# Where VectorE takes the partial sum of a gate product: at the end of its step, or behind the next step's score shift

### What is the reference?

```python
g = jax.nn.sigmoid(gates.reshape(B, S, N_BRANCH, D_MODEL))     # gates: 4096 columns of h @ w_in
y_fox  = fox_attention(fq, fk, fv, ff + fox_f_bias[l])         # 4 heads of 64
hm     = mlstm_chunkwise(mq, mk, mv, mi, mf)                   # 4 heads of 64
y_swa  = swa_attention(sq, sk, sv, swa_sinks[l], swa_bias)     # 8 query heads, window 128
y_conv = short_conv_mixer(cu, cb, cc, conv_w[l])
```

### Which lines change?

`leave(q)` moves from the end of step s to step s+1, behind that step's shift. In steps whose successor is an mLSTM step there is no shift, and it stands first in the next step.

```diff
             for s in range(END + 1):
                 if s < N and kind_of(s) != "lstm":
                     shift(s)
+                if s - 1 in evac_at:
+                    leave(evac_at[s - 1])
                 if s + 1 < N and kind_of(s + 1) == "lstm":
                     mask(s + 1)
...
                 if s in conv_step:
                     convolve(*conv_step[s])
-                if s in evac_at:
-                    leave(evac_at[s])
                 if s in split_at:
                     low_part(split_at[s])
                 if s in swap_at:
```

### What does the profiler show before the change?

The page is one execution under the profiler, slowest core; times in us unless marked ns, Lnnn a source line. Parts: engine busy times, 40 slices in busy tenths (PEclk is TensorE's granted clock), DMA queues, the critical chain, the costliest instruction groups (busy, mean ns, idle before and its releaser), DMA issues. The chain is left out here.

```text
span 3208.0 us, 40647 instructions
## 1 busy us (share of the span) xinstructions
PE 3001.6 (94%) x14913; PEld 2468.9 (77%) x14913; DVE 1982.2 (62%) x2870; ACT 1569.2 (49%) x2491; POOL 491.1 (15%) x429
## 2 busy tenths in 40 slices
PE   7998999898969999959999999989999899999999
PEld 6766999686858878858777787768877778888887
DVE  4336888524668888863432444565576576666685
ACT  4225788533548888854521443344453432223443
POOL 0001210000133333220000010113300032222000
PEclk9999999899979999989999999989999999999999
DMA  3334221302168888761243334367764233333653
GB/s 113 85 122 124 60 60 31 112 22 105 66 235 296 296 288 299 248 211 64 79 133 114 110 97 111 106 213 207 210 229 155 77 87 99 107 115 120 228 159 112
DMA packets 298342, 457.62 MB, mean 143 GB/s; under 512 B 47768, under 2 KB 195295, under 8 KB 285475
## 3 DMA queue, kind: packets, MB, share of 16 engines
q1 hardware_dynamic: 273506, 409.62, 40.2%
q10 hardware_dynamic: 9088, 28.58, 2.3%
q0 software_dynamic: 15552, 16.82, 1.8%
HBM read 400.42 MB, written 117.93 MB: 162 GB/s over the span
## 5 line engine op out<-in xcount | busy, mean ns | idle before, releaser
L2866 DVE TENSOR_TENSOR moe_wgu_low<-moe_raw,moe_wgu_high 128x2048 fp32r<-128x2048 f32 x92 | 206.7, 2289 | 45.4 <-ACT moe_wgu_high L2802 37.9
L234 PE MATMUL ga_gate<-second_h_high,ga_ws_high 128*128 128x512 f32 x448 | 198.1, 442 | 15.4 <-DVE ga_ws_low L4182 13.3
L2802 ACT ACTIVATE moe_wgu_high<-moe_raw 128x2048 fp32r<-128x2048 f32 x92 | 171.2, 1909 | 20.2 <-ACT moe_y L2811 20.2
L236 PE MATMUL ga_gate<-second_h_high,ga_ws_low 128*128 128x512 f32 x448 | 180.1, 402 | 0.0
L235 PE MATMUL ga_gate<-second_h_low,ga_ws_high 128*128 128x512 f32 x448 | 179.6, 401 | 0.0
L234 PE MATMUL up_bank<-second_h_high,up_w_high 128*128 128x512 f32 x352 | 139.0, 395 | 8.9 <-DVE up_w_low L3529 7.3
L234 PE MATMUL pr_acc<-second_h_high,pr_ws_high 128*128 128x512 f32 x336 | 137.9, 410 | 8.7 <-DVE pr_stage L3248 5.5
L2971 POOL DMA_INDIRECT moe_rows<-scratch_ffn_rows,slot_of_block x47 | 110.9, 2359 | 225.3 <-PE moe_turned L2755 158.2
L236 PE MATMUL up_bank<-second_h_high,up_w_low 128*128 128x512 f32 x352 | 138.6, 394 | 0.0
L235 PE MATMUL up_bank<-second_h_low,up_w_high 128*128 128x512 f32 x352 | 138.5, 394 | 0.0
L236 PE MATMUL pr_acc<-second_h_high,pr_ws_low 128*128 128x512 f32 x336 | 131.6, 392 | 0.0
(11 more groups left out here) (672 smaller groups left out, 8618.7 us busy)
## 6 DMA issues: line engine op xcount, KB each, us to landing
moe_raw<-in_w_expert_gate_dram SPq DMA_DIRECT2D x32, 1024.0 KB, 5.1
moe_raw<-in_w_expert_up_dram SPq DMA_DIRECT2D x32, 1024.0 KB, 7.5
moe_raw_down<-in_w_expert_down_dram SPq DMA_DIRECT2D x32, 1024.0 KB, 5.8
scratch_gates<-ga_stage SPq DMA_DIRECT2D x96, 256.0 KB, 2.6
scratch_expert_rows<-moe_y ACTq DMA_DIRECT2D x46, 512.0 KB, 5.2
ga_w<-in_w_in_dram SPq DMA_DIRECT2D x92, 256.0 KB, 3.7
scratch_hidden<-X SPq DMA_DIRECT2D x77, 256.0 KB, 2.1
down_rows<-scratch_hidden SPq DMA_DIRECT2D x73, 256.0 KB, 3.2
```

Source lines behind the costliest of these rows:

```text
L234: nc.tensor.matmul(out, w[0], x[0], start=start, stop=False)
L236: return nc.tensor.matmul(out, w[1], x[0], start=False, stop=stop)
L2802: nc.scalar.activation(wgu[i % 2][0][:, :, m, :], raw[(2 * i + m) % RAW][:].rearrange("p (c n) -> p c n", n=FF), ACT.Copy).then_inc(up_hig ...
L2866: nc.vector.tensor_tensor(wgu[i % 2][1][:, :, m, :], raw[(2 * i + m) % RAW][:].rearrange("p (c n) -> p c n", n=FF), wgu[i % 2][0][:, :, m, ...
```

### How fast was the old version?

| | |
|---|---|
| median of 3 runs | 3215.96 us (3210.84 to 3216.62) |
| the profiled execution | 3209.79 us, its span 3208.0 us |
| TensorE busy | 3001.6 us, 94% |
| TensorE weight loads busy | 2468.9 us, 77% |
| VectorE busy | 1982.2 us, 62% |
| ScalarE busy | 1569.2 us, 49% |
| GpSimd busy | 491.1 us, 15% |
| `ga_stage<-ga_stage,ga_gate`, line 4208 | 96 times, mean 686 ns, 65.9 us |

### What was predicted before the run?

TensorE was taken to bound the stage, with 30 us idle. Terms 3.3 + 5.2 + 7.7 + 1.4 + 5.2 + 2.0 = 24.8 us gave 3234.6 or 3240.8 us by base, midway 3238 us; range 3221 to 3252 us.

### What happened to the run time?

The edit cost 0.9% of the run time.

The changed kernel takes **3241.68 us** (median of 7 runs, 3238.77 to 3254.61); the kernel before, now in 7 runs with the three from above among them, again has a median of 3215.96 us (3210.26 to 3231.73). The ratio is 1.009 (the two medians alone give 1.008), with a 95% interval of 1.0068 to 1.0112: slower by 0.9%. The forecast was 3238 us, in a range of 3221 to 3252 us, with slower at 0.88. The sum of 24.8 us came out at 26.3 us in the stage itself, and it did so with one term a quarter too small and another too large.

What follows compares the result with a forecast made beforehand.

Steps and rivals of the forecast that it cites:

- What bounds the kernel, and the direction: TensorE sets the stage's end; later sums on VectorE make it and SP's queue wait, so the kernel gets slower, chance 0.88.
- Term A: Fox steps: the sum, now behind the shift, ends too late for product q+2 in five places, 3.3 us.
- mLSTM steps, nothing: No shift stands between there, and the sum ends over 1 us ahead of product q+2: zero.
- Term D: Two convolution loads on SP go out later behind the stores of sums, and TensorE's gaps grow: 5.2 us.
- Term C: Exchange of token blocks: SP's loads behind late sums delay the score matmul, 7.7 us, plus 1.4 us at lower clock.
- term B: Window steps: sums end behind the shift, too late for the next product in fourteen places, 5.2 us.
- E: Other queues: partials reloaded and weight quarters loaded 2 to 3 us later in the second half, taken as 2 us.
- Bank rotation covers it: Rival: two banks leave all of product q+1 to take a sum in; about 3213 us, no change, chance 0.08.
- VectorE's freedom wins: Rival: low parts and shifts come 0.6 us earlier, gaps and shift waits shrink; 3206 us, chance 0.04.
- The exchange is cheap: Rival: TensorE has other work or the last block lands in time; exchange costs 1 or 2 us, 3230 us, chance 0.18.
- Late weights: Rival: each of 16 second-half passes loses 1 us to quarters GpSimd adds up too late; 3254 us, chance 0.08.
- Busy time per engine unchanged: Sign expected in the changed kernel's profile: each engine is busy as long as before, as no instruction is added or removed.

Runs made afterwards that it cites:

- keep_exchange: The changed kernel with sums 61, 62 and 63 back at the end of their step; ratio 1.006 to the kernel before, stage 587.75 us.
- low_first: The kernel before with each sum behind its step's low part, still ahead of the next shift; ratio 1.0014, stage 580.5 us.
- only_exchange: The kernel before with only sums 61, 62 and 63 moved behind the next shift; ratio 1.0036, stage 582.4 us.
- keep_both: The changed kernel with sums 57, 58, 61, 62, 63, 65 and 67 at the end of their step; ratio 1.0036 to the kernel before.
- before_sp: The kernel before with SP's block and convolution loads ahead of the store of their step's sum; ratio 0.9995, stage 567.9 us.
- before_sp_early: As before_sp, with the convolution's inputs loaded in steps 65 and 73 instead of 66 and 76; ratio 0.9973 to the kernel before.
- the split one: SP's list as in before_sp_early, but first convolution result stored in step 73, next inputs loaded in step 75; on the kernel before, ratio 0.9954.

### Why was the prediction right, and which term was too small?

**What bounds the kernel, and the direction.** Confirmed. VectorE's list alone was changed, VectorE's busy time fell by 7 us, and the time rose, since TensorE waits for what line 4208 makes.

**Term A, 3.3 us.** Right: five stalls of 1.05, 0.55, 0.53, 0.50 and 0.48 us, and a lag of 3.55 us at product 28.

**mLSTM steps, nothing.** Right in the net, -0.4 us from product 28 to 57, with no wait for a sum. Luck has a part in so small a net: on the way the lag falls from 3.6 to -0.6 us and comes back, by the clock (last section).

**Term D, 5.2 us.** The sum is near, 2.75 + 2.1 = 4.9 us, and its halves are off in opposite ways: 2.1 predicted and 2.75 measured at the first load, 3.1 and 2.1 at the second. The gap ahead of product 69 was forecast at 7.6 us and is 5.81 us. Term C is not the reason: in keep_exchange, where it is gone, the gap is 5.40 us and this half 1.8 us. Why it is less than the working says stays open.

**Term C, 7.7 + 1.4 = 9.1 us: the mis-sized one.** From product 62 to 67 the lag grows by 12.4 us; 0.3 of that is a short wait of term B, so it is 12.0 us, 2.9 too many. The step that was mis-sized is the first one of its working, "SP's block load [...] goes out some 1.7 us later". It was costed at sum and shift alone. In fact the sum that stood behind the swap low part (2122.23 us) and shift 72 kept product 63 waiting for 3.44 us, TensorE then ran at the lower clock (0.50 from 2125.5 to 2128 us), score 73 came late, and shift 73 waited 1.50 us for it. The block load went out at 2130.76 us: against 2119.80 us before, and less the lag of 7.0 us that product 62 shows in raw time (2117.88 - 2110.89), that is 4.0 us late, not 1.7. Everything behind it has that on top: the last block load is 2142.90 - 2123.58 - 7.0 = 12.3 us late, where 10.3 was predicted. The rest of the term stood: 12.1 us between the loads (12 predicted), 7.17 us from issue to cast (6.3 taken, 8.65 as the bound), and one more stretch at 0.50. So 2.0 of the 2.9 us come from the late start and 0.9 from the slower block.

The stall ahead of product 63 could have been read before the run, by the same working as term A. In the kernel before, VectorE and then TensorE:

```profile
2116.94 0.08 DVE L4225 DVE_READ_ACCUMULATOR2_ANT ga_least<- 128x1 f32 x1
...
2114.93 0.39 PE L234 MATMUL ga_gate<-second_h_high,ga_ws_high 128*128 128x512 f32 x1
```

The first is shift 72, which stands behind the low part of the first of the three blocks; the second is product 63. Sum 61, put behind that shift, would end at 2116.94 + 0.69 = 2117.63 us and be seen at 2117.68, which is 2.75 us too late. The list of short waits of term B (0.3 and 0.4 us) does not hold this place, and term C starts one step behind it.

On the transfer of a block the prediction also named the Trainium skill ("DMA: Bandwidth & Descriptors", section "Anatomy of one DMA — SWDGE (gpsimd) path"). That section's fixed 2.0 us and 436 GB/s, an estimate of 4.4 us for this block, are measured on transfers that GpSimd issues. These blocks are issued by SP, so no run here tests the figure, and "the trace does not agree" says more than it can. What the trace has is 6.0 (2130.76 to 2136.79 us) and 7.2 us from issue to cast, the second beside DMA engines that were 88% busy.

**Terms B and E, 5.2 and 2.0 us.** From product 70 to 111 the lag grows by 6.0 us, and 0.3 lie before; of B's share some 4.4 us were due there, and E's 2.0, 6.4 in all. The whole is right, its parts are not. The short waits say that A and B together are 6.8 to 7.1 us (8.5 predicted), so with A's 3.1 taken off B is nearer to 3.7 us than to 5.2, and what is left, some 2.5 us, fits E. That E is the reloads was not tried. One gain that was set off against this is there: the shift waits of the earlier trace rows are gone (product 81 has 1.6 us less lag), and a new one of 1.76 us stands at the exchange. Without that gain some 4 us would be left for E, twice its 2.0.

**How close the whole came.** 24.8 us were forecast and 26.3 measured, but term C was 2.9 us too small and B about 1.5 too large. That the whole missed by only 1.5 us is in part luck.

**The rivals.** *Bank rotation covers it* fell with the first short wait. Here a rule of the Trainium skill is seen at its edge ("Perfetto Trace Analysis", section "Optimizing Tensor Performance": rotate accumulation banks, so that the evacuation of one overlaps the matmuls of the next). The trace agrees with it before, where TensorE waits for no sum, and in low_first, 0.6 us later; with the shift ahead of the sum as well, the same two banks make 17 short waits. *VectorE's freedom wins* fell: the sum ends last in both convolution gaps. *The exchange is cheap* fell: it alone costs 11.5 us in only_exchange. *Late weights* fell: the window steps behind product 70 lost 6 us, as the forecast without it has, and not 16 more.

**What was to be seen.** Some 20 waits below 1 us with 8 to 12 us together were forecast; there are 17 below 1.1 us, with 6.8 us, and three long ones. The 12 us between the block loads and the gap of 5.2 us are as forecast (5.3); the second gap, 7.6 us, is not (5.8). "Busy time per engine unchanged" was wrong: TensorE's rose by 10.7 us with the same instructions, as its mean granted clock went from 0.969 to 0.966.

**What stays open.** The 6.8 us of keep_both that are in no wait for a sum, and why the change costs 17.8 us under SP's list of before_sp (585.76 - 567.94), 25.0 under that of before_sp_early and 21.7 under the split one. By the whole times it costs 0.9% with the original list, and 0.51, 0.72 and 0.66% with these three. Up to product 57 SP's lists are all the same, and yet the change costs 3.2, 8.4, 8.9 and 3.6 us there; behind it 23.2, 9.5, 16.1 and 18.2 us. So up to 5.7 us of the differences between the lists is not SP's order, and that is also the limit to which a term of this kernel can be stated from one trace each.

### What carries over to other kernels?

Before an evacuation is moved later, list its readers: the next matmul of the bank it empties, and each transfer that stands in an in-order queue behind its store, whether that transfer needs it or not. At three sums of 96 this made 12 us here, about half of it through a load that needed nothing of them. Put loads that depend on nothing ahead of stores that wait, and issue a store well ahead of the load that must wait for it to land: these edits of SP's list alone, without the change, made this kernel 0.46% faster. And when a list is simulated, feed each new stall back into the start of the next item, as the missed 2.3 us of term C came from a stall that delayed the score behind it.

### What did the runs show of the hardware that was not expected?

Behind pauses of the same length, in the same places, TensorE is granted a different clock from one execution to the next. In the mLSTM steps TensorE waits four times for 1.51 us, in every trace of the study. The kernel before and before_sp have the same lists on every engine up to step 65. Here are 17 us of each, from 1.3 and 1.2 us ahead of the end of the third of these waits (columns as in the earlier trace rows):

```profile
2007.00:2024.00 17.00, 15.65 (x67) 11.51 (x68) 13.07 (x25) 7.48 (x14) 3.05 (x2) 1.00 0.42 116
```

```profile
2003.50:2020.50 17.00, 15.79 (x55) 11.32 (x56) 10.78 (x22) 5.66 (x11) 2.56 (x2) 0.80 0.39 109
```

The kernel before was granted 1.00 and before_sp 0.80, 12 matmuls fewer in the same 17 us. Other places show the opposite: before_sp is 4.6 us ahead at product 40 and 1.9 us at product 57, with nothing changed so far. So single profiled executions of this stage can't be compared to better than some 3 us, and in one pair of them, with a longer stall in it, to 5.7 us.

A 1 MB block took between 5.3 and 9.2 us from its issue to the cast that reads it, over the runs of this study, with the same bytes and from the same scratch tensor.
